# A decoder layer on eight cores: x-block transposes and u/v projections moved into two interleaved generators

## The chip, the cores and the metric

The program runs on all 8 cores of one Trainium2 chip. Each core computes the same program on its own 2048 tokens, without exchange between cores. The metric is the device time in microseconds (us) of the slowest core.

## The reference, cut to what matters

One hybrid decoder layer, model width 1024, batch 2, 8192 tokens. Cut to the parts that the change and its neighbours touch:

```python
z = h @ w_in[i]                       # columns: pool 512 | q 512 | k 128 | v 128
u_pool = z[..., :POOL_WIDTH]          # "u"
y_pool = pool_mixer(u_pool, ...)      # causal means over 2, 4, 8, 16 tokens
y_attn = sliding_window_attention(q, k, v, attn_sinks[i])   # window 128, 8 q heads, 2 kv heads
mix = concat([y_pool, y_attn]) @ w_out[i]
h = layer_norm(DEEPNORM_ALPHA * h + mix, ...)
ff = square(relu(h @ w_ff1[i])) @ w_ff2[i]
h = layer_norm(DEEPNORM_ALPHA * h + ff, ...)
h = h + sigmoid(h @ w_ple_gate[i] + b) * (p[i] @ w_ple[i])
```

Each core gets 2048 tokens and the 128 tokens before them (the halo, which the window and the pooling look back to).

## The kernel before, in words

A core works through four tiles of 512 tokens (`t` = 0 to 3), each of four blocks of 128 tokens. A tile has these stages:

- **A** (`gen_Apre`): the four x blocks are loaded (with a cast to bf16) and transposed on TensorE into `xT`; then come q (line 550), k (line 568), u and v (`uv_block`, lines 491 and 494), the pooling (lines 602, 605) and its linear map (line 613). Tile 0 also handles the halo block, in `xTh`.
- **attention** (`gen_attn`, two generators: scores line 647, exponential 652, multiplication by the mask 657, values 669) and **wln** (`gen_wln`, two generators: output projection line 713, layer norm, transposes).
- **B** (`gen_B`): the two feed-forward matmuls, lines 743 and 760.
- **C** (`gen_C`, two generators): second layer norm, its transposes, gate (lines 821, 824) and per-layer embedding (829). C of tile t runs beside A of tile t+1.

x blocks go through two buffers, `xb[0]` and `xb[1]`, in turn (`load_xb`, line 478, a DMA that GpSimd issues). A load into a buffer waits for the transposes that read the block before the last. At the end of a tile one block of the next tile, its first, is already loaded.

All weight pieces, the x blocks for A, the embeddings `pb` and the constants are loaded by DMAs that the GpSimd engine (POOL) issues, in program order; a DMA that waits for a buffer holds all that stands behind it on POOL, the small layer-norm steps of lines 510 and 511 among them. Weights use six slots (`ws`, `try_load`). The layer-norm constants and the residual x blocks `xf` go over SyncE (SP).

The program order on each engine is made by a planner, `FW.schedule`, before anything runs. A generator yields batches of operations; the planner always places the batch whose first operation has the earliest estimated start, and at equal estimates the generator that stands first in its list. Estimates come from fixed costs: 1.0 us for a DMA issue on POOL, bytes by 300 KB per us plus 2.0 us for its landing, 0.07 us for a transpose, 1.0 us between a writer and a reader. The first operation of a batch is all that is looked at:

```python
def est_start(self, d):
    eng = d[1]
    return max(eng.free, self._ready_time(self._deps(eng, d[3], d[4])))
...
best = min(cands, key=lambda st: self.est_start(st[1][0]))
for d in best[1]:
    self.commit(d)
```

In the text T-1 stands for the eight transposes of the halo block and T0, T1, ... for those of x block 0, 1, ...; block 4t is the first of tile t. A transposed block is copied out of the bank by `evac` (lines 464, 466), three times in four on ScalarE and once on VectorE.

Of the kernel before, what the change touches and what calls it, by code (L numbers as in the profile page):

```python
# [253 lines left out]
NBLK = 16  # L254
# [9 lines left out]
def build_nc(stop=None):  # L264
# [37 lines left out]
    with ExitStack() as st:  # L302
        fw = FW(nc, st)
# [17 lines left out]
        def late_consts():  # L321
            fw.dma(POOL, Ap.ap[:], apool_d, writes=[Ap])
            fw.dma(POOL, Apf.ap[:], apoolf_d, writes=[Apf])
            fw.dma(POOL, Wp.ap[:], w_pool.rearrange("g c d -> c g d"), writes=[Wp])
            fw.dma(POOL, Mk.ap[:], mask_d, writes=[Mk])
            fw.dma(POOL, Mf.ap[:], maskf_d, writes=[Mf])
        def late_consts_sp():
            fw.dma(SP, G1.ap[:], g1_d, writes=[G1], nbytes=1 << 19); fw.dma(SP, B1.ap[:], b1_d, writes=[B1], nbytes=1 << 19)
            fw.dma(SP, G2.ap[:], g2_d, writes=[G2], nbytes=1 << 19); fw.dma(SP, B2.ap[:], b2_d, writes=[B2], nbytes=1 << 19)
# [6 lines left out]
        xb = [fw.sbuf("xb%d" % i, [128, D], BF16) for i in range(2)]  # L336
        xf = [fw.sbuf("xf%d" % i, [128, D], F32) for i in range(2)]
        xT = fw.sbuf("xT", [128, 8, 512], BF16)
        xTh = fw.sbuf("xTh", [128, 8, 128], BF16)
# [61 lines left out]
        def nbg(n=1):  # L401
            while True:
                free = [(bstate["i"] + j) % 8 for j in range(8) if ((bstate["i"] + j) % 8) not in bstate["held"]]
                if len(free) >= n:
                    break
                yield
            got = free[:n]
            bstate["i"] = (got[-1] + 1) % 8
            for g_ in got:
                bstate["held"].add(g_)  # L410
            return [banks[g_] for g_ in got]
# [19 lines left out]
        def pview(i, sl):  # L431
            src, k, c = pieces[i]
            return slots[sl].ap[:, 0:k * c].rearrange("p (k c) -> p k c", c=c)

        def try_load(maxn=None):
            n = 0
            while free_slots and ring["load"] < len(pieces) and (maxn is None or n < maxn):
                i = ring["load"]; ring["load"] += 1
                sl = free_slots.pop(0)
                piece_slot[i] = sl  # L440
                k, c = pieces[i][1], pieces[i][2]
                fw.dma(POOL, pview(i, sl), pieces[i][0], writes=[slots[sl]], nbytes=128 * k * c * 4,
                       on_commit=lambda i=i: piece_ok.add(i))
                n += 1

        def acquire(i):
            while i not in piece_ok:
                yield
            sl = piece_slot[i]
            return slots[sl], pview(i, sl)  # L450

        def release(i):
            free_slots.append(piece_slot[i])
            try_load()
# [4 lines left out]
        def evac(dst_ap, src_ap, bk, writes, eng=None, c=0.65):  # L459
            if eng is None:  # L460
                eng = DVE if (cnt["ev"] % 4 == 3) else ACT
                cnt["ev"] += 1
            if eng is ACT:
                fw.op(ACT, lambda h: h.activation(dst_ap, src_ap, AF.Copy), reads=[bk], writes=writes, c=c, done=fb(bk))  # L464
            else:
                fw.op(DVE, lambda h: h.tensor_copy(dst_ap, src_ap), reads=[bk], writes=writes, c=c, done=fb(bk))

        def transpose_to(src_buf, src_ap_fn, n, dst_buf, dst_ap, eng=None):
            (bk,) = yield from nbg()
            pv = bk.ap[:].bitcast(BF16)  # L470
            for k in range(n):
                fw.op(PE, lambda h, k=k: h.transpose(pv[:, k * 128:(k + 1) * 128], src_ap_fn(k), ident.ap[:]),  # L472
                      reads=[src_buf, ident], writes=[bk], signal=(k == n - 1), c=0.07)
            yield
            evac(dst_ap, pv[:, 0:n * 128].rearrange("p (k t) -> p k t", t=128), bk, [dst_buf], eng, c=0.2 + n * 0.07)
            yield

        def load_xb(gbl):
            s = xb[(gbl + 1) % 2]
            fw.dma(POOL, s.ap[:], x[(gbl + 1) * 128:(gbl + 2) * 128, :], writes=[s], nbytes=1 << 19)  # L480
            return s
# [6 lines left out]
        def uv_block(xT_ap_fn, xT_buf, wu_b, wu, wv_b, wv, par, blk):  # L488
            bu, bv = yield from nbg(2)
            for k in range(8):  # L490
                fw.op(PE, lambda h, k=k: h.matmul(bu.ap[:], xT_ap_fn(k), wu[:, k, :], start=(k == 0), stop=(k == 7)),  # L491
                      reads=[xT_buf, wu_b], writes=[bu], signal=(k == 7))
            for k in range(8):
                fw.op(PE, lambda h, k=k: h.matmul(bv.ap[:, 0:128], xT_ap_fn(k), wv[:, k, :], start=(k == 0), stop=(k == 7)),
                      reads=[xT_buf, wv_b], writes=[bv], signal=(k == 7), c=0.07)
            yield
            evac(uu[par].ap[:, blk, :], bu.ap[:], bu, [uu[par]])
            evac(Vv[par].ap[:, blk, :].rearrange("p (h d) -> p h d", d=65)[:, :, 0:64],
                 bv.ap[:, 0:128].rearrange("p (h d) -> p h d", d=64), bv, [Vv[par]], c=0.3)
            yield  # L500
# [24 lines left out]
        wln_cnt = {}  # L525
        st_ = {"xb_next": None}

        def gen_Apre(t):
            par = t % 2
            p0 = t * PT  # L530
            if t == 0:
                s = st_["xb_next"]
                st_["xb_next"] = load_xb(0)
                try_load(2)
                yield from transpose_to(s, lambda k, s=s: s.ap[:, k * 128:(k + 1) * 128], 8, xTh, xTh.ap[:])
            for b in range(4):
                gbl = t * 4 + b
                s = st_["xb_next"]
                if gbl + 1 < NBLK:
                    st_["xb_next"] = load_xb(gbl + 1)  # L540
                if t == 0 and b == 2:
                    try_load()
                    late_consts()
                    late_consts_sp()
                yield from transpose_to(s, lambda k, s=s: s.ap[:, k * 128:(k + 1) * 128], 8, xT, xT.ap[:, :, b * 128:(b + 1) * 128])
            wq_b, wq = yield from acquire(p0 + 0)
            for qc in range(4):
                (bk,) = yield from nbg()
# [35 lines left out]
                yield  # L584
            wu_b, wu = yield from acquire(p0 + 2)
            wv_b, wv = yield from acquire(p0 + 3)
            if t == 0:
                yield from uv_block(lambda k: xTh.ap[:, k, :], xTh, wu_b, wu, wv_b, wv, 1, 3)
            for b in range(4):
                yield from uv_block(lambda k, b=b: xT.ap[:, k, b * 128:(b + 1) * 128], xT, wu_b, wu, wv_b, wv, par, b)  # L590
            release(p0 + 2); release(p0 + 3)
            for b in range(4):
                first = (t == 0 and b == 0)
# [257 lines left out]
        def main_line():  # L851
            for t in range(4):
                yield from gen_Apre(t)
                fw.spawn(gen_attn(t, 0))
                fw.spawn(gen_attn(t, 1))
                fw.spawn(gen_wln(t, 0))
                fw.spawn(gen_wln(t, 1))
                while prog["wln"] < t:
                    yield
                yield from gen_B(t)  # L860

        def c_line(cp):
            for t in range(4):
                while prog["B"] < t:
                    yield
                if t < 3:
                    yield from gen_C(t, cp, (cp, cp + 2), 2)
                else:
                    yield from gen_C(t, cp, (cp,), 4)

        def c_line_x(cp):
            while prog["B"] < 3:
                yield
            handoff([aT], [v for v in cbufs[cp].values() if isinstance(v, Buf)] + cbufs[cp]["tt"])
            yield from gen_C(3, cp, (cp,), 4)

        st_["xb_next"] = load_xb(-1)
        fw.schedule([main_line(), c_line(0), c_line(1), c_line_x(2), c_line_x(3)])
        fw.final_wait(SP, h2 + [cbufs[2]["hs"], cbufs[3]["hs"]])
        fw.emit()  # L880
# [77 lines left out]
```

How the kernel before makes its waits and increments, by code:

```python
            def run(h):  # L235
                for it in eng.prog:
                    if it[0] == "w":
                        h.wait_ge(it[1], it[2])
                    else:
                        inst = it[1](h)
                        if it[2] is not None:
                            inst.then_inc(it[2], it[3])
```

## Time and profile before

| what | value |
|---|---|
| profiled execution, time | 1026.95 us |
| its span, slowest core (core 0) | 1025.3 us (other cores 1014.1 to 1023.0) |
| runs | 1030.14 and 1109.29 us, median 1069.71 us |
| TensorE matmuls busy | 791.7 us, 77% of the span |
| VectorE, ScalarE, GpSimd busy | 412.8, 244.7, 226.3 us (40%, 24%, 22%) |
| mean granted TensorE clock, core 0 | 0.889 |
| DMA traffic | 123.26 MB, mean 120 GB/s |

The span runs from the first to the last instruction; the execution's own time is 1.65 us more. PE is TensorE's matmuls, PEld its weight loads, DVE VectorE, ACT ScalarE, POOL GpSimd. The bytes of a DMA are those written, so an x block that is read as 512 KB of f32 counts as 256 KB of bf16. In a timeline row the first number is the start, the second the duration of the group in us, and the bracket gives the idle time before it and what ended it.

### The profile page before, as it was taken

How to read it: one execution, taken by the hardware profiler on the slowest of the kernel's cores; microseconds unless marked ns; L12 is line 12 of the kernel's file. 1: busy time of each engine (PE TensorE's matmuls, PEld its weight loads, DVE VectorE, ACT ScalarE, POOL GpSimd, SP SyncE). 2: the span in 40 equal slices, each digit the busy share in tenths (PEclk: the TensorE clock that was granted, in tenths of full speed). 3: DMA queues.
4: the chain of work that ended last, by engine and by line, in shares of the span. 5: the costliest groups of instructions: out<-in, count | busy, mean ns of one | idle time of the engine just before them, and what ended most of it. 6: DMA issues, size and time to landing. Idle time of an engine off the chain costs nothing.

```text
span 1025.3 us, 12144 instructions; the slowest of 8 cores (1014.1 to 1025.3 us)
## 1 busy us (share of the span) xinstructions
PE 791.7 (77%) x4234; PEld 380.1 (37%) x4312; DVE 412.8 (40%) x639; ACT 244.7 (24%) x487; POOL 226.3 (22%) x227
## 2 busy tenths in 40 slices
PE   0676379998498649999589748999779756999957
PEld 0343134443244324444245323444334322444422
DVE  1024744201365673410436573320245474440087
ACT  1154023200126413300024512310023531330012
POOL 1301421112322141111223132111224123111042
PEclk9997679999699669999789887999979876999979
DMA  9999079997648919999819917999636952999702
GB/s 189 133 155 158 5 93 155 161 139 103 90 93 144 185 13 153 162 136 135 121 41 173 191 37 101 164 155 153 97 60 117 200 106 30 158 166 142 111 0 83
DMA packets 112270, 123.26 MB, mean 120 GB/s; under 512 B 11729, under 2 KB 104017, under 8 KB 112210
## 3 DMA queue, kind: packets, MB, share of 16 engines
q0 software_dynamic: 106736, 103.59, 72.1%
q1 hardware_dynamic: 5474, 18.89, 5.3%
q8 instruction: 36, 0.59, 0.2%
q14 instruction: 24, 0.20, 0.1%
HBM read 217.66 MB, written 8.39 MB: 220 GB/s over the span
## 4 chain that ended last, share of the span: by engine, by line
PE 69%; DMA 11%; DVE 10%; issue 5%; ACT 3%; POOL 2%; DVEq 0%; POOLq 0%; ACTq 0%
PE bk L743 22%; PE bk L760 22%; PE bk L713 7%; DMA xb<-x 6%; PE bk L821 6%; PE bk L472 3%; DMA Mf<-c_mask_first 3%; PE bk L550 2%; DVE ovl L517 2%; PE bk L491 2%; PE bk L824 2%; PE bk L829 2%; DMA ws<-w_in 1%; DVE ovl L657 1%; ACT ovl L690 1%
## 5 line engine op out<-in xcount | busy, mean ns | idle before, releaser
L743 PE MATMUL bk<-xT,ws 128*128 128x512 bf16 x1001 | 230.0, 391 | 6.6 <-ACT xT L464 2.9
L760 PE MATMUL bk<-ws,ovl 128*128 128x512 bf16 x1004 | 220.6, 379 | 8.7 <-DVE ovl L750 7.6
L743 PEld LDWEIGHTS bk<-xT,ws 128*128 128x128 bf16 x1024 | 102.5, 100 | 133.2 <-issue 19.3
L750 DVE TENSOR_TENSOR ovl<-rl 128x512 bf16<-128x512 f32 x128 | 88.6, 692 | 154.7 <-ACT rl L748 154.7
L760 PEld LDWEIGHTS bk<-ws,ovl 128*128 128x128 bf16 x1024 | 100.2, 98 | 129.1 <-issue 10.0
L179 POOL DMA_DIRECT2D ws<-w_ff x64 | 56.6, 884 | 312.8 <-PE bk L743 209.5
L748 ACT ACTIVATE rl<-bk 128x512 f32<-128x512 f32 x128 | 76.4, 597 | 168.4 <-PE bk L743 165.0
L767 DVE SCALAR_TENSOR_TENSOR h<-h,bk 128x512 f32<-128x512 f32 x32 | 19.9, 683 | 211.0 <-PE bk L760 211.0
L464 ACT ACTIVATE xT<-bk 128x1024 bf16<-128x1024 bf16 x22 | 22.5, 1024 | 329.5 <-PE bk L472 329.5
L713 PE MATMUL bk<-ws,ovl 128*128 128x512 bf16 x244 | 73.5, 456 | 8.0 <-ACT ovl L652 3.4
L472 PE MATMUL bk<-ident,xb 128*128 128x128 bf16 x136 | 16.0, 291 | 76.0 <-DMA xb<-x 75.9
L821 PE MATMUL bk<-ws,h2T 128*128 128x512 bf16 x217 | 53.5, 388 | 1.1 <-ACT pT L464 0.6
L472 PE MATMUL bk<-ident,hbA 128*128 128x128 bf16 x64 | 7.9, 299 | 54.1 <-DVE hbA L517 40.6
L713 PEld LDWEIGHTS bk<-ws,ovl 128*128 128x128 bf16 x256 | 27.9, 115 | 43.2 <-issue 26.8
L472 PEld LDWEIGHTS bk<-ident,xb 128*128 128x128 bf16 x136 | 12.4, 130 | 79.5 <-issue 78.8
L652 ACT ACTIVATE ovl<-bk 128x512 bf16<-128x512 f32 x64 | 34.9, 614 | 26.5 <-PE bk L647 26.4
L179 POOL DMA_DIRECT2D ws<-w_in x16 | 14.4, 904 | 110.7 <-PE bk L760 36.7
L472 PE MATMUL bk<-ident,ovl 128*128 128x128 bf16 x144 | 16.7, 270 | 28.0 <-DVE ovl L517 24.2
L837 DVE SCALAR_TENSOR_TENSOR tt<-tt,bk 128x512 f32<-128x512 f32 x28 | 19.2, 686 | 46.5 <-ACT tt L834 35.0
L519 POOL TENSOR_TENSOR h<-h,B 128x1024 f32<-128x1024 f32 x14 | 35.5, 2552 | 5.7 <-DVE hbC L517 5.6
L510 POOL TENSOR_SCALAR veA<-mvA 128x1 f32<-128x1 f32 x16 | 6.9, 429 | 130.4 <-DVE mvA L508 120.7
L464 ACT ACTIVATE ovl<-bk 128x512 bf16<-128x512 f32 (+3 forms) x40 | 24.4, 616 | 45.6 <-PE bk L550 20.8
(114 smaller groups left out, 859.3 us busy)
## 6 DMA issues: line engine op xcount, KB each, us to landing
ws<-w_ff POOLq DMA_DIRECT2D x64, 1024.0 KB, 14.4
ws<-w_in POOLq DMA_DIRECT2D x8, 1024.0 KB, 10.4
xf<-x SPq DMA_DIRECT2D x16, 512.0 KB, 10.6
ws<-w_out POOLq DMA_DIRECT2D x8, 1024.0 KB, 11.8
ws<-w_ple_gate POOLq DMA_DIRECT2D x8, 1024.0 KB, 10.4
out<-h SPq DMA_DIRECT2D x14, 512.0 KB, 6.6
xb<-x POOLq DMA_DIRECT2D x17, 256.0 KB, 10.3
ws<-w_in POOLq DMA_DIRECT2D x8, 256.0 KB, 5.8
```

Source lines behind the costliest of these rows:

```text
L179: eng.prog.append(("i", (lambda h, o=out_ap, i=in_ap, k=kw: h.dma_start(out=o, in_=i, **k)), semc.sem, 16))
L464: fw.op(ACT, lambda h: h.activation(dst_ap, src_ap, AF.Copy), reads=[bk], writes=writes, c=c, done=fb(bk))
L472: fw.op(PE, lambda h, k=k: h.transpose(pv[:, k * 128:(k + 1) * 128], src_ap_fn(k), ident.ap[:]), reads=[src_buf, ident], writes=[bk], sign ...
L491: fw.op(PE, lambda h, k=k: h.matmul(bu.ap[:], xT_ap_fn(k), wu[:, k, :], start=(k == 0), stop=(k == 7)), reads=[xT_buf, wu_b], writes=[bu], ...
L519: fw.op(POOL, lambda h: h.tensor_tensor(dap, wap, B.ap[:], op=ALU.add), reads=[wb, B], writes=[db], c=2.4)
L652: fw.op(ACT, lambda h, bk=bk, E=E: h.activation(E.ap, bk.ap[:], AF.Exp, scale=0.125), reads=[bk], writes=[E], c=0.5, done=fb(bk))
L713: fw.op(PE, lambda h, bk=bk, c=c, wv_=wv_, b=b: h.matmul(bk.ap[:], yT4[:, b, c, :], wv_[:, c, :], start=(c == 0), stop=(c == 7)), reads=[y ...
L743: fw.op(PE, lambda h, bk=bk, k=k, fc=fc, w1=w1: h.matmul(bk.ap[:], w1[:, k, fc * 128:(fc + 1) * 128], xT.ap[:, k, :], start=(k == 0), stop ...
L748: fw.op(ACT, lambda h, bk=bk, r=r: h.activation(r.ap[:], bk.ap[:], AF.Relu), reads=[bk], writes=[r], c=0.6, done=fb(bk))
L750: fw.op(DVE, lambda h, r=r, c=c: h.tensor_tensor(aT3[:, c, :], r.ap[:], r.ap[:], op=ALU.mult), reads=[r], writes=[aT], c=0.62)
L760: fw.op(PE, lambda h, c=c, j=j, b=b, w2=w2, acc=acc: h.matmul(acc[b].ap[:], aT3[:, c, b * 128:(b + 1) * 128], w2[:, j, :], start=(c == 0), ...
L821: fw.op(PE, lambda h, bg_=bg_, k=k, wv_=wv_, hT=hT: h.matmul(bg_.ap[:], hT.ap[:, k, :], wv_[:, k, :], start=(k == 0), stop=False), reads=[ ...
```

## The change

The transposes of a tile and the u/v projections are each split into two generators, one for even and one for odd blocks. Before the tile loop both buffers are filled (halo and block 0); at the end of its blocks each generator loads its first block of the next tile. The loads of the remaining weights and of the constants of tile 0 come after both generators have ended.

```diff
+        def gen_T(t, s2):
+            if t == 0 and s2 == 1:
+                sl = xb[0]
+                yield from transpose_to(sl, lambda k, sl=sl: sl.ap[:, k * 128:(k + 1) * 128], 8, xTh, xTh.ap[:])
+                load_xb(1)
+            for i, b in enumerate((s2, s2 + 2)):
+                gbl = t * 4 + b
+                sl = xb[(gbl + 1) % 2]
+                yield from transpose_to(sl, lambda k, sl=sl: sl.ap[:, k * 128:(k + 1) * 128], 8, xT, xT.ap[:, :, b * 128:(b + 1) * 128])
+                if i == 0:
+                    load_xb(gbl + 2)
+                elif t < 3:
+                    load_xb(4 * (t + 1) + s2)
+            yield
+            tcnt[t] += 1
...
             if t == 0:
-                s = st_["xb_next"]
-                st_["xb_next"] = load_xb(0)
                 try_load(2)
-                yield from transpose_to(s, lambda k, s=s: s.ap[:, k * 128:(k + 1) * 128], 8, xTh, xTh.ap[:])
-            for b in range(4):
-                gbl = t * 4 + b
-                s = st_["xb_next"]
-                if gbl + 1 < NBLK:
-                    st_["xb_next"] = load_xb(gbl + 1)
-                if t == 0 and b == 2:
-                    try_load()
-                    late_consts()
-                    late_consts_sp()
-                yield from transpose_to(s, lambda k, s=s: s.ap[:, k * 128:(k + 1) * 128], 8, xT, xT.ap[:, :, b * 128:(b + 1) * 128])
+            tcnt[t] = 0
+            fw.spawn(gen_T(t, 1))
+            yield from gen_T(t, 0)
+            while tcnt[t] < 2:
+                yield
+            if t == 0:
+                try_load()
+                late_consts()
+                late_consts_sp()
...
-            if t == 0:
-                yield from uv_block(lambda k: xTh.ap[:, k, :], xTh, wu_b, wu, wv_b, wv, 1, 3)
-            for b in range(4):
-                yield from uv_block(lambda k, b=b: xT.ap[:, k, b * 128:(b + 1) * 128], xT, wu_b, wu, wv_b, wv, par, b)
+            uvcnt[t] = 0
+
+            def gen_uv(s2):
+                if t == 0 and s2 == 1:
+                    yield from uv_block(lambda k: xTh.ap[:, k, :], xTh, wu_b, wu, wv_b, wv, 1, 3)
+                for b in (s2, s2 + 2):
+                    yield from uv_block(lambda k, b=b: xT.ap[:, k, b * 128:(b + 1) * 128], xT, wu_b, wu, wv_b, wv, par, b)
+                yield
+                uvcnt[t] += 1
+            fw.spawn(gen_uv(1))
+            yield from gen_uv(0)
+            while uvcnt[t] < 2:
+                yield
             release(p0 + 2); release(p0 + 3)
...
-        st_["xb_next"] = load_xb(-1)
+        load_xb(-1)
+        load_xb(0)
```

## Rows read from the trace of the kernel before

**Rows 1.** The page: chain that ended last, shares of the span by engine.
```profile
PE 69%; DMA 11%; DVE 10%; issue 5%; ACT 3%; POOL 2%; DVEq 0%; POOLq 0%; ACTq 0%
```
**Rows 2.** Stretches of core 0: start:end, length, busy time by engine, PEclk, DMA.
```profile
251.60:382.80 131.20, 83.16 (x551) 43.36 (x559) 76.77 (x122) 40.12 (x88) 42.72 (x39) 0.80 0.59 101
495.00:621.00 126.00, 84.35 (x558) 44.08 (x568) 74.98 (x121) 41.93 (x89) 39.30 (x38) 0.82 0.61 105
```
**Rows 3.** Timeline of tile 0's start, POOL's issues and PE's last x block.
```profile
31.01 0.53 POOL L179 DMA_DIRECT2D xb<-x  x1 [15.18 <-PE bk L472]
31.53 1.78 POOL L179 DMA_DIRECT2D ws<-w_in  x2
...
35.64 1.01 PE L472 MATMUL bk<-ident,xb 128*128 128x128 bf16 x8 [3.86 <-DMA xb<-x]
...
37.34 0.61 POOL L179 DMA_DIRECT2D Mf<-c_mask_first  x1
```
**Rows 4.** DMA issues of tile 0's start: issuer, KB each, median us to landing.
```profile
xb<-x POOLq DMA_DIRECT2D x1, 256.0 KB, 4.5
...
Mf<-c_mask_first POOLq DMA_DIRECT2D x1, 512.0 KB, 32.8
Ap<-c_apool POOLq DMA_DIRECT2D x1, 256.0 KB, 25.6
Wp<-w_pool POOLq DMA_DIRECT2D x1, 128.0 KB, 28.3
...
ws<-w_in POOLq DMA_DIRECT2D x1, 256.0 KB, 13.7
```
**Rows 5.** Timeline of tile 0: first pooling matmul, first multiplication by the mask.
```profile
62.64 0.22 PE L602 MATMUL bk<-Ap,u 128*128 128x128 bf16 x1
...
70.28 0.43 DVE L657 TENSOR_TENSOR ovl<-ovl,Mf 128x512 bf16<-128x512 bf16 x1 [4.94 <-DMA Mf<-c_mask_first]
```
**Rows 6.** Stretches of tile 0 around the mask's landing, columns as in rows 2.
```profile
60.00:70.00 10.00, 7.37 (x92) 5.26 (x91) 0.99 (x2) 5.87 (x12) 1.75 (x2) 1.00 1.04 150
70.00:80.00 10.00, 4.45 (x46) 3.01 (x45) 4.95 (x17) 8.15 (x26) 0.00 (x0) 0.67 1.13 152
```
**Rows 7.** Timeline from tile 0 to tile 1, POOL, PE and DVE.
```profile
253.40 1.09 POOL L179 DMA_DIRECT2D xb<-x  x2
...
254.47 0.77 POOL L179 DMA_DIRECT2D pb<-p  x1
...
257.84 1.60 POOL L511 TENSOR_TENSOR rstdC<-veC,cm 128x1 f32<-128x1 f32 x1
...
266.51 1.01 PE L472 MATMUL bk<-ident,xb 128*128 128x128 bf16 x8 [14.07 <-DMA xb<-x]
...
267.75 1.01 PE L472 MATMUL bk<-ident,xb 128*128 128x128 bf16 x8 [0.22 <-DMA xb<-x]
268.07 0.62 POOL L179 DMA_DIRECT2D xb<-x  x1 [8.63 <-PE bk L472]
268.31 2.35 DVE L517 TENSOR_TENSOR hbC<-h,B 128x1024 bf16<-128x1024 f32 x2
...
272.20 1.01 PE L472 MATMUL bk<-ident,xb 128*128 128x128 bf16 x8 [3.45 <-DMA xb<-x]
...
273.01 1.91 PE L472 MATMUL bk<-ident,hbC 128*128 128x128 bf16 x16
...
275.57 2.97 PE L550 MATMUL bk<-xT,ws 128*128 128x512 bf16 x7 [0.22 <-issue]
```
**Rows 8.** Timelines from tile 1 to 2 and from tile 2 to 3, PE.
```profile
511.15 1.01 PE L472 MATMUL bk<-ident,xb 128*128 128x128 bf16 x8 [0.62 <-DMA xb<-x]
...
515.12 1.01 PE L472 MATMUL bk<-ident,xb 128*128 128x128 bf16 x8 [2.96 <-DMA xb<-x]
...
749.14 1.01 PE L472 MATMUL bk<-ident,xb 128*128 128x128 bf16 x8 [0.30 <-DMA xb<-x]
...
754.78 2.30 PE L821 MATMUL bk<-ws,h2T 128*128 128x512 bf16 x7 [0.22 <-issue]
```

More of the change, by code:

```diff
@@ L526, in build_nc @@
         st_ = {"xb_next": None}
+        tcnt = {}
+        uvcnt = {}
+        def gen_T(t, s2):
[13 more added lines that the diff above has]
+            tcnt[t] += 1
         def gen_Apre(t):
```

## The prediction, as recorded before the changed kernel ran

> **What bounds the kernel now.** I read the chain of waits on the page first. TensorE holds 69% of it, DMAs 11%, VectorE 10% [rows 1]. So most of the span is matmul time that this change leaves as it is, and what can move lies in the stretches where TensorE waits. The view by stretches shows where these are: from the end of one feed-forward stage (B) to the start of the next, tile 1 takes 131.2 us with TensorE busy for 83.2, tile 2 126.0 with 84.4 [rows 2]. All of the change lies in such stretches, in their first part, and in the start of tile 0. I then read the timeline there, and the landing times of the DMAs.
>
> At a tile boundary TensorE transposes the block that is already there and waits for two x blocks issued together, at 253.40. They let T5 start at 266.51 and T6 at 267.75, 1.24 apart [rows 7]. Only T5's end frees the buffer for block 7, so that load is issued at 268.07, and TensorE stands still once more for 3.45 us, until T7 at 272.20 [rows 7]. So a tile boundary has two waits for loads, one after the other. C's transposes (273.01) and q (275.57) stand behind the second.
>
> At the start of tile 0 the limit is POOL's order and then the DMA. Block 3's load is issued at 31.01, and from 31.53 the remaining weights and the constants follow without a wait, the mask Mf last, at 37.34 [rows 3]. Mf lands 32.8 us later, and VectorE stands ready for it: its first multiplication by the mask starts at 70.28, and a DMA ends the idle time before it [rows 4, 5]. What delays these issues delays the whole attention of tile 0.
>
> **The change, part by part: the three later boundaries.** Both first blocks of the tile are now loaded early, so T4 and T5 run straight away and free both buffers, and the loads of blocks 6 and 7 are issued where those of 5 and 6 were. The third load and its wait go. The instructions stay the same in number (as many transposes, copies and loads), only their places change.
>
> Walking through the planner's rule, I find the load of block 6 ahead of pb and that of block 7 behind it: at an equal estimate the main generator comes before C's, and the spawned one comes last. In the kernel before pb stood behind both [rows 7]. pb writes as many bytes as an x block, so I shift the second of the two by one spacing, 1.24. T7 then starts at 267.75 + 1.24 = 268.99 in place of 272.20: 3.2 us won. In tile 2, 511.15 + 1.24 = 512.39 in place of 515.12: 2.7 us [rows 8]. What follows T7 before q, 275.57 - 272.20 = 3.37 us of C's transposes and copies, moves with it. In tile 3 C's transposes had been put ahead of the last block, so less is left to win: 749.14 + 1.24 + 3.37 = 753.75 in place of 754.78, 1.0 us [rows 8]. The sum is 6.9 us.
>
> Bounds: nothing below, if C's work takes the time that is freed (the loss that lies below nothing is a rival, below). Above, if pb stays behind both loads (3 x 1.24 more) and C's transposes run in the first wait (once more some 1.2 a tile, half of the 2.35 us that VectorE's step before them takes [rows 7]): 6.9 + 3.7 + 3.6 = 14.2. I take the walk's 6.9, since every row of it is a row of this boundary.
>
> **The start of tile 0.** The remaining weights and the constants now wait until both generators have ended. On POOL that means: the loads of blocks 4, 3 and 5, then the weights. The load of block 5 waits for T3. I put block 3's load at 32.0, behind the load of block 4 and the transposes whose buffer it takes, some 1.0 later than at 31.01; with the 4.5 us to landing [rows 4] and half a spacing (0.6) for block 4's bytes ahead of it, T3 starts at 37.1 in place of 35.64 and ends at 38.1. Block 5's load goes out at 38.4 and the weights at 38.9, 7.4 us later than 31.53 [rows 3].
>
> From there the DMA sets the pace. Before, block 3 and the 4.75 MB up to Mf took from 31.01 to 70.2, or 39.2 us, at 0.128 MB per us. Now block 5 takes block 3's place in the same row of transfers: 38.4 + 39.2 = 77.6. So Mf lands 7.4 us later. The u/v matmuls are hardly touched (their last weights land 13.7 us after the issue, at 46 before and at 53.5 now [rows 4], about when v is due); pooling, which started at 62.64 [rows 5], has to wait for Ap until 35.0 + 25.6 + 7.4 = 68.0, and the map for Wp until 36.1 + 28.3 + 7.4 = 71.8 [rows 4]; 35.0 and 36.1 are their issues, which follow each other on POOL between 31.53 and 37.34 [rows 3]. Both are through by 77.6. What is late next is thus again Mf, and the cost is 7.4 us. It is 5.9 if block 4's load doesn't delay block 3 at all, and 8.1 if it delays it by a full spacing more than I took.
>
> A wait of this length falls just where the clock is about to go. In the 10 us up to 70 the granted clock is 1.00 (2.4 GHz) and TensorE is busy for 7.37; in the next 10 us, after the waits around the mask, it is 0.67, a mixture with the lower level, 1.2 GHz [rows 6]. If it falls already in front of the scores, what TensorE does between the map and the mask, under 3 us, doubles at most: up to 2.9 us more. The Trainium skill, "TensorE: Matmul & The Clock Gate", section "Part 1: The HAM clock gate", says that the array is throttled by default and only activity releases it; by that rule the longer wait would be paid for twice, 10.3 us for the start in place of 7.4. I keep 7.4, since Mf's landing, which no clock moves, comes after that work.
>
> **The u and v projections.** Five or four blocks of 16 matmuls each, in an order of PE that runs them one behind the other in either version; the two generators need four banks at once instead of two, of eight. Price nothing: TensorE's own queue covers the copies before and after. If the order shifts against C's work, the bound is what order alone makes of equal work: tiles 1 and 2 differ by 5.2 us, so 2.6 either way for a tile, and 2.6 x 1.7 (the root of three) = 4.5 for three.
>
> **The sum.** 1026.95 + 7.4 - 6.9 = 1027.4 on the scale of the profiled execution. The shown median, 1069.71, lies halfway between two runs of which the lower, 1030.14, is the one near the profile, so I count from there; with half of those 3.2 us I give 1029.
>
> **The rivals.** (a) The boundaries give all that they can. C's transposes fill the first wait and the start pays least: 1026.95 + 5.9 - 14.2 = 1018.7. For it speaks that VectorE's copy of T5 no longer stands between C's layer norm and its last step (268.31 follows the copy of the block transposed at 266.51 [rows 7]). Against it: the planner places the batch of load and transposes by the load alone, early, and PE keeps that order.
>
> (b) Slower: POOL's queue holds the layer norm. The change adds a second load for the next tile at the end of a boundary, and both wait for the last transposes. If the planner places them ahead of C's steps on POOL (before, the last of these ran at 257.84 [rows 7]), then these wait until T7 has been read, at 270.0 in tile 1. Behind it come POOL's step (0.8), three VectorE steps of about 1.2 for each of two streams (7.2) and the transposes (2.6): q at 280.6 in place of 275.57, 5.0 lost; in tile 2 about as much, in tile 3 nothing, as it loads no next tile. 1026.95 + 7.4 + 10.0 - 1.0 = 1043.4. It decides from the point at which the estimate for those loads lies before that of the layer norm. Against it: the estimate holds the modelled landing of blocks 6 and 7, which came late enough before.
>
> (c) The boundary wins nothing and the start is paid in full, with the clock: 1026.95 + 7.4 + 2.9 = 1037.3. For it: C has TensorE work of its own that fits anywhere. Against it: in tile 1 and 2 C's transposes stand behind the same wait.
>
> **How the numbers follow.** My forecast gets 0.50, (a) 0.20, (b) 0.13, (c) 0.17. The range reaches from (a), less the 4.5 of order, at 1014, to (b) on the scale of the lower run, at 1046; the ends left out are chances of order that add up. A measurement of this kernel can tell about 2% from no change, some 20 us. All four cases lie within it. For more than that downwards every bound and the order would have to add up, 0.07; upwards (b) with the clock's price and with the order against it, 0.08; that leaves 0.85.
>
> **What would show it.** Right: at the start, w_in and the constants issued near 39 and the first multiplication by Mf near 77.6, with pooling waiting for Ap; at each boundary two transposes at once, one long wait of 11 to 14 us, no second wait of 3 us, and q some 3 us earlier after B's end. Wrong: Mf near 70 (the start costs nothing), a POOL step of line 510 or 511 behind the next tile's loads (b), q no nearer to B's end (c), or the stretches of rows 2 changed by more than 5 us, which would mean that the order of C, attention and wln decides more than the loads.

## The result, and the profile after

The changed kernel is slower: 1.0223 of the time before, 95% interval 1.0196 to 1.0249 (medians 1050.59 and 1026.53 us; whether it is more than 2% the interval leaves open). Some executions fall into a slower state of the chip, as three of the ten of the kernel before did here (1109.29 to 1162.34 us), and all medians and ratios here and below leave these out. I had forecast 1029 with a range up to 1046. The profiled execution, at 1042.66 us, is the quickest of the changed kernel's; its span is 1041.0 us against 1025.3. So the trace shows 15.7 us of a loss that by the ratio is some 23.

The page's chain by engine looks as it did [rows 1]; TensorE's share is the same, VectorE has one point more:

```profile
PE 69%; DVE 11%; DMA 10%; issue 4%; ACT 3%; POOL 2%; DVEq 0%; POOLq 0%; ACTq 0%
```

A chain by engine doesn't show where the time went, stretches do. I cut each core's trace at three marks of a tile: the end of B (the start of its last residual sum), the first multiplication by the mask, and the first square of the next B. Means over the eight cores, in us:

| stretch | before | after |
|---|---|---|
| start to first mask, tile 0 | 70.6 | 77.6 |
| end of B to mask, tiles 1, 2, 3 | 70.7, 68.1, 67.2 | 66.8, 67.2, 64.4 |
| mask to B, tiles 0, 1, 2, 3 | 71.1, 59.4, 57.8, 61.3 | 71.5, 69.0, 67.8, 58.6 |
| last B's end to the end | 45.5 | 45.3 |
| span | 1019.3 | 1035.8 |

The start lost 7.0, the boundaries won 3.9 + 0.9 + 2.8 = 7.6, and the stretch from the mask to B, which the change does not touch, lost 9.6 and 10.0 in tiles 1 and 2 and won 2.7 in tile 3.

**The start**, in the timeline of the changed kernel's slowest core (answers rows 3 and 5):

```profile
39.25 0.53 POOL L179 DMA_DIRECT2D xb<-x  x1 [6.20 <-PE bk L472]
39.78 1.79 POOL L179 DMA_DIRECT2D ws<-w_in  x2
...
69.27 0.27 PE L626 MATMUL bk<-Ap,u 128*128 128x128 bf16 x1 [4.60 <-DMA Ap<-c_apool]
...
78.34 0.42 DVE L681 TENSOR_TENSOR ovl<-ovl,Mf 128x512 bf16<-128x512 bf16 x1 [5.76 <-DMA Mf<-c_mask_first]
```

The weights go out at 39.78 in place of 31.53, pooling waits for Ap, and the mask comes 8.1 us later on this core.

**A boundary**, from tile 0 to tile 1 (answers rows 7):

```profile
263.66 1.06 PE L472 MATMUL bk<-ident,xb 128*128 128x128 bf16 x16
...
265.23 0.56 POOL L179 DMA_DIRECT2D xb<-x  x1
265.78 0.75 POOL L179 DMA_DIRECT2D pb<-p  x1
...
275.45 1.01 PE L472 MATMUL bk<-ident,xb 128*128 128x128 bf16 x8 [10.73 <-DMA xb<-x]
...
278.01 1.01 PE L472 MATMUL bk<-ident,xb 128*128 128x128 bf16 x8 [1.55 <-DMA xb<-x]
...
281.32 2.82 PE L845 MATMUL bk<-ws,h2T 128*128 128x512 bf16 x8 [0.16 <-issue]
```

Sixteen transposes at once, one long wait (10.73 us) and a short one (1.55) in place of the 14.07 and 3.45 of before, pb between the two loads, and no third load to wait for: the boundary does what it was to do. After it C's gate (line 845) comes first, no longer q.

**From the mask to B.** The same stretch in both kernels, tiles 0 to 3 of the slowest core, in the view by stretches (as in rows 2: length; busy time and number of instructions of PE, PEld, DVE, ACT and POOL; granted clock of TensorE; DMA share and GB/s). First before:

```profile
70.30:141.50 71.20, 34.58 (x216) 18.13 (x220) 41.77 (x67) 19.84 (x54) 18.76 (x14) 0.69 0.56 81
326.80:386.80 60.00, 34.08 (x227) 17.92 (x232) 39.26 (x66) 19.16 (x53) 17.28 (x14) 0.69 0.62 112
567.10:625.20 58.10, 33.25 (x227) 17.70 (x232) 35.86 (x68) 19.52 (x53) 16.42 (x15) 0.75 0.53 96
804.80:867.40 62.60, 35.84 (x215) 18.09 (x220) 36.38 (x66) 19.90 (x54) 16.32 (x14) 0.68 0.52 104
```

Then after:

```profile
78.30:153.20 74.90, 38.94 (x220) 18.74 (x220) 41.58 (x66) 19.69 (x54) 18.77 (x14) 0.64 0.50 74
330.70:401.20 70.50, 36.80 (x219) 18.18 (x220) 41.41 (x67) 20.22 (x54) 18.69 (x14) 0.70 0.52 101
582.60:650.00 67.40, 34.03 (x222) 17.61 (x223) 41.46 (x67) 20.35 (x54) 18.20 (x14) 0.72 0.55 105
825.60:883.90 58.30, 33.68 (x231) 17.56 (x232) 39.45 (x66) 19.24 (x53) 16.58 (x14) 0.71 0.63 114
```

In tiles 1 and 2 the stretch grows by 10.5 and 9.3 us on these cores. TensorE's busy time rises by 2.7 and 0.8 us, VectorE's by 2.2 and 5.6, with the same work and at about the same clock: the stretch is longer by waiting, and in tile 2 by VectorE's instructions taking longer as well. Tile 0 of the kernel before was about as long as the two new ones.

What the waiting is, the timeline of tile 1 shows. Before, the first half of the first block's output projection (line 713; 512 of the 1024 columns) ends at 337.7, and VectorE adds the residual (line 717) at once:

```profile
334.49 3.19 PE L713 MATMUL bk<-ws,ovl 128*128 128x512 bf16 x7 [0.90 <-ACT ovl L652]
...
337.79 0.69 DVE L717 SCALAR_TENSOR_TENSOR y<-xf,bk 128x512 f32<-128x512 f32 x1 [2.91 <-PE bk L713]
```

After (the projection is line 737, the sum 741, the masks 681):

```profile
338.92 3.57 PE L737 MATMUL bk<-ws,ovl 128*128 128x512 bf16 x8 [0.41 <-ACT ovl L464]
...
343.83 0.42 DVE L681 TENSOR_TENSOR ovl<-ovl,Mk 128x512 bf16<-128x512 bf16 x1 [4.09 <-ACT ovl L676]
...
349.22 0.43 DVE L681 TENSOR_TENSOR ovl<-ovl,Mk 128x512 bf16<-128x512 bf16 x1 [3.40 <-ACT ovl L676]
...
351.23 0.69 DVE L741 SCALAR_TENSOR_TENSOR y<-xf,bk 128x512 f32<-128x512 f32 x1
...
359.01 0.79 DVE L513 TENSOR_SCALAR y<-y,mvA,rstdA 128x1024 f32<-128x1024 f32 x1
...
361.54 2.33 POOL L519 TENSOR_TENSOR h<-y,B 128x1024 f32<-128x1024 f32 x1
361.67 2.75 DVE L513 TENSOR_SCALAR ovl<-ovl,mvA,rstdA 128x1024 f32<-128x1024 f32 x1 [0.20 <-POOL rstdA L511]
...
367.03 1.01 PE L472 MATMUL bk<-ident,hbA 128*128 128x128 bf16 x8 [7.86 <-DVE hbA L517]
...
371.12 9.20 PE L737 MATMUL bk<-ws,ovl 128*128 128x512 bf16 x32
391.30 1.01 PE L472 MATMUL bk<-ident,hbA 128*128 128x128 bf16 x8 [10.99 <-DVE hbA L517]
```

That half of the projection ends at 342.5, but in VectorE's program order the masks of the second attention blocks stand ahead of the sum; VectorE waits for two of them, 4.09 and 3.40 us, and the sum starts 8.7 us late. Then both layer norms run side by side, TensorE waits 7.86 us, does the projections of both second blocks in a row (four halves), and waits 10.99 us for the second pair of layer norms. I call this the slow order, that of before the quick one. Before, tile 0 alone had it; after, tiles 0, 1 and 2.

Not all of the price is waiting. VectorE's step of line 513 takes 0.79 us at 359.01, and 2.75 at 361.67, where it starts while GpSimd's step of line 519 runs. With two layer norms side by side this happens more often: in tiles 1 and 2 of the changed kernel four layer-norm steps of VectorE each start so and take 2.7 to 3.4 us; before, three did in tile 1 (2.7 to 3.4 us) and two in tile 2 (2.1 and 3.3). No run separates this part from the waiting; both come with the order.

Why did the planner choose it? What it knows of a sum is that it needs the residual block xf, a load on SyncE. SyncE's and GpSimd's issues show the change. After (SPq stands for the DMAs that SyncE issues):

```profile
326.92 2.69 SPq L179 DMA_DIRECT2D out<-h  x2
327.39 1.75 POOL L179 DMA_DIRECT2D ws<-w_ff  x2 [5.60 <-PE bk L853]
329.69 1.42 SPq L179 DMA_DIRECT2D xf<-x  x2
```

Before:

```profile
319.20 1.51 SPq L179 DMA_DIRECT2D xf<-x  x2
...
326.83 0.34 SPq L179 DMA_DIRECT2D out<-h  x1
```

Before, xf stands ahead of C's last store; after, behind both of C's last stores. C's end frees three weight slots, and the planner books all DMAs one behind the other at 300 KB per us, so three pieces of 2 MB, as it counts them, push the planned landing of a later xf by 21 us (2,097,152 / 300,000 = 7.0 us each). In the plan the sum then comes late and the masks go first. The planner's own numbers, which follow from the code of the two kernels alone, bear this out: in tile 1 it expects the first half of the projection done at 381.9 us of its own time and xf at 392.3 after the change, 377.3 and 360.6 before. In both kernels the tiles in which it expects xf behind that half are just those with the slow order.

On the chip xf was there. The first of the two loads, issued at 329.69, landed 11.6 us later, at 341.3, before that half of the projection ended at 342.5:

```profile
xf<-x SPq DMA_DIRECT2D x1, 512.0 KB, 11.6
```

The theory that the experiments test is thus that the planned landing of xf makes the order, and the order the loss; the rivals are that the loads, the late start, or the u/v generators themselves cost the time.

### The profile page after: what moved, and what is told of

It reads as the page before. It is cut to its first block, busy times and chain, and to the rows that moved or that the text cites. A ratio compares the mean times of both kernels' runs of the same rounds, so it can differ in the third digit from the quotient of the medians.

```text
span 1041.0 us, 12227 instructions; the slowest of 8 cores (1030.0 to 1041.0 us)
## 1 busy us (share of the span) xinstructions
PE 803.8 (77%) x4312; PEld 382.5 (37%) x4312; DVE 423.5 (41%) x639; ACT 247.2 (24%) x487; POOL 228.8 (22%) x227
## 4 chain that ended last, share of the span: by engine, by line
PE 69%; DVE 11%; DMA 10%; issue 4%; ACT 3%; POOL 2%; DVEq 0%; POOLq 0%; ACTq 0%
PE bk L767 22%; PE bk L784 21%; PE bk L737 6%; PE bk L845 6%; DMA xb<-x 6%; DMA Mf<-c_mask_first 3%; PE bk L472 3%; DVE ovl L517 2%; PE bk L565 2%; DVE ovl L513 2%; PE bk L491 2%; PE bk L848 2%; PE bk L853 2%; DVE stA L506 1%; PE bk L671 1%
## 5 line engine op out<-in xcount | busy, mean ns | idle before, releaser
L784 PE MATMUL bk<-ws,ovl 128*128 128x512 bf16 x1024 | 221.7, 379 | 7.7 <-DVE ovl L774 7.7
L737 PE MATMUL bk<-ws,ovl 128*128 128x512 bf16 x256 | 78.2, 469 | 3.7 <-ACT ovl L464 2.0
L472 PE MATMUL bk<-ident,xb 128*128 128x128 bf16 x136 | 14.1, 276 | 69.3 <-DMA xb<-x 69.3
L845 PE MATMUL bk<-ws,h2T 128*128 128x512 bf16 x224 | 56.0, 395 | 0.7 <-ACT h2T L464 0.4
L472 PEld LDWEIGHTS bk<-ident,xb 128*128 128x128 bf16 x136 | 11.5, 124 | 71.8 <-issue 71.1
L681 DVE TENSOR_TENSOR ovl<-ovl,Mk 128x512 bf16<-128x512 bf16 x60 | 25.1, 423 | 23.7 <-ACT ovl L676 22.1
```

The costliest lines, as they stand in the source:

```text
L681: fw.op(DVE, lambda h, E=E, m=m: h.tensor_tensor(E.ap, E.ap, m, op=ALU.mult), reads=[E, m_b], writes=[E], c=0.43)
L737: fw.op(PE, lambda h, bk=bk, c=c, wv_=wv_, b=b: h.matmul(bk.ap[:], yT4[:, b, c, :], wv_[:, c, :], start=(c == 0), stop=(c == 7)), reads=[y ...
L784: fw.op(PE, lambda h, c=c, j=j, b=b, w2=w2, acc=acc: h.matmul(acc[b].ap[:], aT3[:, c, b * 128:(b + 1) * 128], w2[:, j, :], start=(c == 0), ...
L845: fw.op(PE, lambda h, bg_=bg_, k=k, wv_=wv_, hT=hT: h.matmul(bg_.ap[:], hT.ap[:, k, :], wv_[:, k, :], start=(k == 0), stop=False), reads=[ ...
```

## The experiments

Ratios are to the kernel before, with their 95% intervals; rows of stretches are those of the slowest core, from the mask to B unless said otherwise.

**1. The changed kernel with u/v in one generator.**

```diff
-            fw.spawn(gen_uv(1))
-            yield from gen_uv(0)
-            while uvcnt[t] < 2:
-                yield
+            if t == 0:
+                yield from uv_block(lambda k: xTh.ap[:, k, :], ..., 1, 3)
+            for b in range(4):
+                yield from uv_block(lambda k, b=b: xT.ap[...], ..., par, b)
```

> The changed kernel with the u/v projections in one generator again; the two transpose generators stay. Theory (order): the time is lost in tiles 1 and 2 between the first multiplication by the mask and B (69.0 and 67.8 us in place of 59.4 and 57.8, mean over cores), because the planner puts the residual sums of line 741 behind the masks of the second attention blocks. In this variant it puts them back in tile 1 and not in tile 2, so tile 1's stretch returns to about 59 and the whole is some 10 us below the changed kernel, 1.012 of the kernel before. Rival (loads): the second load for the next tile and the late start make the loss, and u/v has no part in it: as the changed kernel, 1.022.

Measured: 1.0091 (1.0063 to 1.0118). Tiles 1 and 2:

```profile
332.30:391.90 59.60, 34.49 (x231) 17.86 (x232) 39.41 (x67) 19.55 (x54) 16.88 (x15) 0.69 0.64 119
572.70:640.00 67.30, 33.57 (x219) 17.07 (x220) 41.43 (x67) 20.22 (x54) 18.20 (x14) 0.73 0.58 103
```

Tile 1 came back (59.7, mean over cores), tile 2 did not (68.1), as the theory says; the ratio is a little below its 1.012. So the u/v generators do take part, by one step of order: in the changed kernel all of C's gates of tile 1 stand ahead of the four matmuls of the pooling map on PE, here one stands between the third and the fourth, so C ends after xf has been planned.

**2. The kernel before with u/v alone in two generators** (the lines of the change, on the other kernel).

> The kernel before with only the u/v projections in two generators. Theory (order): tiles 1 and 2 keep their order, tile 3 gets the better one, so 3 us less after the mask of tile 3: 0.997 to 1.000 of the kernel before. Rival (banks): two generators that hold four banks cost u/v time by themselves, a few us in each tile: 1.005 or more, with the stretch from q to the mask longer in tiles 0 to 3.

Measured: 0.9972 (0.9959 to 0.9985). Tile 3 is what changed:

```profile
806.30:865.80 59.50, 35.24 (x231) 17.90 (x232) 39.33 (x68) 19.10 (x53) 16.64 (x15) 0.69 0.64 116
```

Mean 58.5 in place of 61.3; from the end of B to the mask 70.9, 67.2, 68.3, within 1.1 us of before. The generators have no price of their own that shows here; the rival falls. Tile 3's gain is the one that the changed kernel has there too (58.6).

**3. The changed kernel with tile 0's start undone.**

```diff
-            tcnt[t] = 0
-            fw.spawn(gen_T(t, 1))
...
+            if t == 0:
+                for gb in range(-1, 4):
+                    if gb >= 0:
+                        load_xb(gb + 1)
+                    if gb == 2:
+                        try_load(); late_consts(); late_consts_sp()
+                    yield from transpose_to(...)
+                load_xb(5)
+            else:
+                ... as changed
```

> The changed kernel with tile 0's transposes in a row again and the weights and constants issued right behind block 3's load, as in the kernel before; tiles 1 to 3 stay as changed. Theory (order): the first multiplication by the mask comes back from 77.6 to about 70.5 (mean over cores), the stretches of tiles 1 and 2 stay long: 7 us below the changed kernel, 1.015 of the kernel before. Rival (start): the late start also spreads the cores and is the greater part of the loss: 1.005 or less.

Measured: 1.0097 (1.0063 to 1.0130). The mask is back at 70.7 (mean), tiles 1 and 2 stay at 68.6 and 68.4. Mean spans of the profiled executions differ by 6.5 (1029.3 and 1035.8), as the theory says. The ratio, though, lies between the theory's 1.015 and the rival's 1.005: some 13 us came back (1.0223 to 1.0097), more than half of the loss, so on the slowest core the start is worth more than its 7 us. The spans of the eight cores show where: over the executions the slowest core lies 9.0 us above the mean of the eight in the changed kernel, 5.6 here. That fits the rival's first half, that the late start also spreads the cores; how it would do so stays open. But the loss doesn't need the late start undone to go: experiment 5 keeps it and is quicker than the kernel before.

**4. The kernel before with xf planned late.**

```diff
+            while t in (1, 2) and cst['rel'].get(t - 1, 0) < 2:
+                yield
             xfs = load_xf(t * 4 + s2)
```

> The kernel before with one edit: in tiles 1 and 2 the residual loads of wln are planned only after both C generators of the tile before have ended, and so behind the weight loads that C's end releases. No operation is added or removed. Theory (order): the planner then expects these loads behind the weights and puts the residual sums behind the masks, as in the changed kernel; the stretch from the mask to B grows by 8 to 10 us in tile 1 and in tile 2, the whole by 16 to 20 us, 1.016 to 1.020. Rival (loads): the order of wln costs nothing, since the loads land long before they are needed: 1.00, stretches within 2 us.

Measured: 1.0171 (1.0149 to 1.0192). Tiles 1 and 2:

```profile
326.80:394.80 68.00, 35.90 (x233) 18.37 (x234) 41.20 (x68) 19.54 (x53) 18.41 (x14) 0.67 0.54 97
577.50:644.90 67.40, 35.33 (x231) 18.22 (x232) 41.27 (x67) 19.92 (x54) 18.77 (x15) 0.70 0.55 98
```

Means 67.6 and 67.7 in place of 59.4 and 57.8: two lines that issue two loads some 8 us later (327.34 in place of 319.20 in tile 1) make most of the loss of both tiles (8.2 and 9.9 us of 9.6 and 10.0) in a kernel without any split. The loads do land later here too, so this run does not tell the plan from the chip. The next does.

**5. The changed kernel, the planner's estimate alone.**

```diff
             xs = max(issue_end, self.dma_free)
-            self.dma_free = xs + nbytes / 300e3
+            if eng.name == "sp":
+                xs = issue_end
...
-            self.evtime[ev] = self.dma_free + 2.0
+            self.evtime[ev] = xs + nbytes / 300e3 + 2.0
+            if eng.name != "sp":
+                self.dma_free = xs + nbytes / 300e3
```

> The changed kernel with one edit in the planner alone: the landing of a load that SyncE issues is estimated from its own issue, no longer from the end of all DMAs planned so far. No operation, load or dependence is changed, only the order that the planner makes of them. Theory (planned landing): the residual loads are then expected early, the residual sums go ahead of the masks of the second attention blocks in tiles 0 to 2, and the stretch from the mask to B falls to about 61 us in tiles 0 to 2 (61.3 is what tile 3 of the kernel before has in the same order), from 71.5, 69.0 and 67.8; tile 3 goes from 58.6 to 61: some 20 to 24 us below the changed kernel, 0.998 to 1.004 of the kernel before. Rival (real landing): the residual loads or C's work are really late behind the weights; then the engines wait in the new order too and the time stays within 5 us of the changed kernel, 1.017 or more.

Measured: 0.9961 (0.9942 to 0.9979), so quicker than the kernel before, and a little below the 0.998 that I expected at best. Tiles 0 to 3:

```profile
78.00:137.20 59.20, 33.73 (x215) 17.39 (x220) 35.63 (x66) 19.14 (x52) 16.32 (x14) 0.75 0.56 88
316.20:379.30 63.10, 36.00 (x215) 18.14 (x220) 36.41 (x67) 19.90 (x54) 16.31 (x14) 0.68 0.56 105
564.50:625.10 60.60, 35.56 (x215) 17.65 (x220) 35.22 (x66) 20.14 (x54) 16.35 (x14) 0.73 0.58 107
805.00:867.40 62.40, 35.67 (x215) 17.95 (x220) 36.40 (x67) 19.83 (x54) 16.33 (x14) 0.68 0.53 101
```

Means 60.1, 61.8, 60.3, 61.5. The late start is still in this kernel (mask at 77.6). On this core all sums together wait 4.2 us for a residual load, once (idle time of their engine until this load, in us, and how often):

```profile
  DMA xf<-x: 4.2, 1
```

So the hopeful estimate is nearly true, and the rival (real landing) falls. The edit also takes SyncE's stores out of the row in which the planner books GpSimd's loads; no run tries this part alone, but the stretch from B's end to the mask (66.4, 68.4, 65.0) stays within 1.2 us of the changed kernel's.

**6. The kernel before with the same edit.**

> The kernel before with the same edit of the planner alone. Theory (planned landing): tile 0, which has the slow order in the kernel before as well (71.1 us from the mask to B), gets the order of tile 3 (61.3); tiles 1 to 3 keep theirs: 9 to 10 us less, 0.991 of the kernel before. Rival (tile 0 is held by something else, the full DMA queue or the low clock there): 0.998 or more.

Measured: 0.9908 (0.9882 to 0.9935). Tile 0:

```profile
70.20:130.30 60.10, 36.02 (x219) 17.68 (x220) 35.48 (x66) 19.85 (x54) 16.33 (x14) 0.72 0.59 91
```

Tile 0's 71.1 us were the slow order too, not the DMA queue or the clock.

**7. The changed kernel, the count ahead of the next tile's loads.**

```diff
-                elif t < 3:
-                    load_xb(4 * (t + 1) + s2)
-            yield
             tcnt[t] += 1
+            if t < 3:
+                load_xb(4 * (t + 1) + s2)
+            yield
```

> The changed kernel with the next tile's x loads placed after the generators have counted themselves done, so that q need not wait for these loads in the plan. Theory (barrier): q then stands ahead of C's first gates in all three tiles, so q starts 15 to 17 us after the end of B in place of 23.4 and 21.6, but the stretch from the end of B to the mask, with the same work in it, stays within 2 us of 67; and since the plan gives tile 1 the good order after the mask and tile 2 the slow one, the whole is 9 to 10 us below the changed kernel, 1.009 to 1.013. Rival (barrier is the loss): the place of q makes the loss in both tiles and both come back: 1.003 or less.

Measured: 1.0068 (1.0048 to 1.0088). Tiles 1 and 2:

```profile
328.50:388.30 59.80, 33.86 (x227) 17.97 (x232) 39.37 (x67) 19.13 (x53) 16.64 (x15) 0.69 0.62 115
570.20:637.50 67.30, 32.90 (x215) 17.51 (x220) 41.37 (x67) 20.26 (x54) 18.22 (x14) 0.70 0.53 100
```

q starts 16.5, 15.4 and 15.4 us after B's end (23.4, 21.6 and 14.9 in the changed kernel), yet B's end to the mask is 65.5, 69.3 and 64.4: where q stands is worth little (tiles 2 and 3 lie 0.3 and 0.6 us past what I expected), the order after the mask is worth 9 us. The ratio is a little below the expected 1.009.

**8. All three repairs.**

> All three repairs on the changed kernel: tile 0's start as before, the next tile's x loads after the count, and the planner's estimate for SyncE's loads without the weights' backlog. Theory: the start costs nothing (7 back), the boundaries keep their gain (8), the stretches after the mask are near 61, 59, 61 and 59 us (10 less than before in tile 0, 3 more in tile 2, 2 less in tile 3): 17 us below the kernel before, 0.983. Rival (the gains share one cover and don't add up): 0.991 or more, no better than the planner's edit alone.

Measured: 0.9797 (0.9772 to 0.9823), median 1006.53 us, a little below the expected 0.983. Tiles 0 to 3:

```profile
70.20:130.70 60.50, 35.27 (x215) 17.66 (x220) 35.49 (x67) 19.97 (x54) 16.35 (x14) 0.73 0.59 92
311.50:370.60 59.10, 33.43 (x227) 17.93 (x232) 39.41 (x68) 19.12 (x53) 16.87 (x15) 0.68 0.64 113
551.40:611.90 60.50, 35.53 (x215) 17.81 (x220) 35.24 (x67) 20.16 (x54) 16.37 (x14) 0.73 0.57 107
789.20:848.10 58.90, 33.12 (x227) 17.63 (x232) 39.54 (x67) 19.40 (x54) 16.75 (x15) 0.71 0.65 126
```

The mask of tile 0 is at 70.1, B's end to the mask 65.8, 67.6, 64.0: the split's own gain at the boundaries is there, and the two costs are gone. This version beats both kernels.

## Why the prediction was wrong

- **The start: right.** 7.4 us expected, 7.0 measured (mean over cores); the weights at 38.9 expected, 39.78 measured; pooling waits for Ap at 69.27 where I had 68.0. What I did not size is the spread of the cores: undoing the start gives some 13 us in the ratio. (The 8.1 that I gave as the start's upper value should be 8.6 by its own words, 7.4 + 1.24; nothing hangs on it.)
- **The boundaries: right in sum, in part by luck.** 6.9 expected, 7.6 measured, with pb between the loads as the planner's rule says; but the three parts are 3.9, 0.9 and 2.8 where I had 3.2, 2.7 and 1.0, and in tiles 1 and 2 they did not come by way of an earlier q. The sign I had named, q nearer to B's end, was a poor one: q came later after B's end in tiles 1 and 2 (23.4 and 21.6 us in place of 20.4 and 19.3), since it is planned only after the next tile's loads and C's gates went ahead of it, while the mask came earlier.
- **The step that failed: "the bound is what order alone makes of equal work: tiles 1 and 2 differ by 5.2 us, so 2.6 either way".** Order alone made 9.6 and 10.0 us in two tiles. The bound came from two tiles that happened to have the quick order, both of them, after the mask, and the sum put that stretch at nothing: "All of the change lies in such stretches, in their first part, and in the start of tile 0". The price of the other order stood in the trace of before: from the mask to B tile 0 took 71.1 us, tile 1 59.4. That is 11.7 us for one tile. My upper end of 1046 had no order in it at all; with this much for a single tile it would have been some 1058, above the 1050.59 measured. The last sign of being wrong that I named did come: from the end of B to the next B tiles 1 and 2 take 5.7 and 9.1 us more, tile 3 5.5 less.
- **"Price nothing" for u and v** missed the same thing. The generators cost nothing themselves (experiment 2) and decided, in tile 1, on which side of xf's planning C ended (experiment 1). I had priced the work that moves and not the plans that hang on it.
- **The rivals.** (b), the next tile's loads ahead of C's layer norm on POOL, did not happen, and (c) had the start right and the boundaries wrong. My upper end, from (b), was 1046; the median is 1050.59. None of the rivals had the cause.

## What to carry to other kernels

Where a planner fixes each engine's order from estimates, an edit can change the order far from its own lines, and the price of that is not the spread between neighbouring tiles: look for the longest instance of each stage in the trace of before, and ask what would put the others into that state. A stage that is longer with the same instructions on every engine has an order to read, engine by engine, before a cause is looked for in bandwidth or clock. And a planner that books all DMAs in one line can delay small loads on paper that the chip lands in time; that estimate alone was worth 0.9% here in the kernel before.

## What the runs showed of the hardware

I had weighed a lower clock in the longer wait at the start as a cost of up to 2.9 us. The clock did fall: in the stretch of 5 us after Ap's wait it is granted at 0.50, the lower level, and pooling runs at half speed. Its matmuls start 0.11 us apart, where those of the kernel before, at full clock, start 0.055 apart:

```profile
54.00:64.00 10.00, 10.00 (x72) 5.50 (x70) 0.92 (x3) 2.74 (x6) 0.00 (x0) 1.00 1.15 166
69.00:74.00 5.00, 3.73 (x32) 3.33 (x32) 0.69 (x1) 1.68 (x3) 0.00 (x0) 0.50 1.11 159
74.00:78.00 4.00, 3.74 (x35) 2.45 (x36) 0.00 (x0) 3.12 (x7) 0.00 (x0) 0.50 1.04 150
```

```profile
70.01 0.31 PE L626 MATMUL bk<-Ap,u 128*128 128x128 bf16 x1
70.12 0.31 PE L629 MATMUL bk<-Apf,u 128*128 128x128 bf16 x1
```

It cost nothing that can be seen: the mask's landing comes later than this work, as I had argued for leaving the term out. The Trainium skill ("TensorE: Matmul & The Clock Gate", "Part 1: The HAM clock gate") states that the default state is throttled and that activity releases the throttle. The fall agrees with that: the granted clock is 1.00 from 54 to 64, while TensorE is busy throughout, and 0.50 from 69 to 78, after it stood idle for 4.60 us. Its price here was hidden.

The profiled spans of the eight cores lie between 1030.0 and 1041.0 us in the changed kernel and between 1014.1 and 1025.3 before. By the ratio the loss is some 7 us more than the profiled executions show. Over the twelve executions of the changed kernel the mean of the eight spans is 1038.8 us, where the profiled one has 1035.8, and the slowest core lies 9.0 us above that mean, where the profiled one has 5.2. So about 3 us lie in all cores and 4 in their spread. With the start as before that distance is 5.2 to 5.7 us in every kernel here; in experiments 1, 5 and 7, which keep the late start, it is 6.9, 7.4 and 5.5. Why the late start spreads the cores in three kernels of four is left open.
